# Half-contraction partial sums at the start, wide constants, activations in DRAM and new priorities in a hybrid retention and SSD layer

## The diff under test

The first loads come by halves of the contraction: the halves 0 of `xT` and of two slabs of `w_in` before the second scale slab `ada3`, and the last chunk of `xT` before `ada0` and `ada1`. For 20 of the 24 projection tiles the two halves of the contraction are summed in separate PSUM tiles; the first is copied to SBUF in float32, and the second is added to it. Diagonal constants are made in one operation for each group (10 in place of 48). The prompts' FFN activations `aT` are stored to DRAM and read back for the down projection. Each head's weights come as two loads of half the size, the output weights' scaled half through two smaller tiles. Single stages get other priorities (`LEVELS`), some loads other triggers, and the operations are scheduled once, with the waits for reused memory added behind it.

```diff
+XA, HG, EV, LB, LZ, LMB, NSF = 3, (3, 6), 3, 1.6, 1.55, 1.32, 3
-        o = Op(len(self.ops), alts, (self.level, len(self.ops)), self.tag)
+        o = Op(len(self.ops), alts, (self.level + LEVELS.get((self.tag, self.level), 0), len(self.ops)), self.tag)
...
-            self.schedule({}, cap)
+            order = self.schedule({}, cap)
...
-        order = self.schedule(extra)
...
-            deps[o.idx] = o.w | self.psdeps.get(o.idx, set())
+            deps[o.idx] = o.w | extra.get(o.idx, set()) | self.psdeps.get(o.idx, set())
...
     ada_f32(2)
-    xT_load(2, 0)
-    half_load("w_in0", w0, w_in_d[0], 0)
-    ada_f32(3)
-    P.dma(SP, cst, cf_d[:, 0:396])
-    xT_load(2, 1)
-    o_w0 = half_load("w_in0", w0, w_in_d[0], 1)
-    P.dma(SP, smalls, brow(R_SMALL, 48))
-    half_load("w_in1", w1, w_in_d[1], 0)
-    o_w1 = half_load("w_in1", w1, w_in_d[1], 1)
-    xT_load(0, 0)
-    xT_load(0, 1)
+    for q in range(2):
+        xT_load(2, q)
+        o_w0 = half_load("w_in0", w0, w_in_d[0], q)
+        if q == 0:
+            P.dma(SP, cst, cf_d[:, 0:396])
+        o_w1 = half_load("w_in1", w1, w_in_d[1], q)
+        xT_load(0, q)
+        if q == 0:
+            P.dma(SP, smalls, brow(R_SMALL, 48))
+            xT_load(1, 0)
+            ada_f32(3)
+    xT_load(1, 1)
...
-    chain = [xTo[(0, 0)], xTo[(0, 1)]]
+    chain = [xTo[(0, 1)], xTo[(1, 1)]]
...
-    xT_load(1, 0, after=[ada[0][1]])
-    xT_load(1, 1, after=[ada[1][1]])
-    chain += [xTo[(1, 0)], xTo[(1, 1)]]
...
     for ct in range(8):
-        for j in range(5):
-            ts(diagw4[:, ct, j, :], ident_f, cols[:, C_CONVW + ct * 5 + j:C_CONVW + ct * 5 + j + 1], ALU.mult, eng=(DVE, POOL))
+        tt(diagw4[:, ct, :, :], ident_f.unsqueeze(1).to_broadcast([128, 5, 128]),
+           cols[:, C_CONVW + ct * 5:C_CONVW + ct * 5 + 5].unsqueeze(2).to_broadcast([128, 5, 128]), ALU.mult, (DVE, POOL))
...
+    SPLIT = {(GA, 1, 2), (GB, 0, 0), (GB, 0, 1), (GB, 1, 0), (GB, 1, 1)}
+    LVH = (0.4, 0.45)
...
+                    if (g, i, ck) in SPLIT:
+                        P.level = LVD[(g, i)]
+                        wv = w.rearrange("p (k n) -> p k n", k=8)
+                        half = []
+                        for q in range(2):
+                            P.level = LVH[q]
+                            ps = P.ps("start")
+                            for kt in range(q * 4, q * 4 + 4):
+                                mm(ps, wv[:, kt, j * 128:(j + 1) * 128], hA3[ck][:, kt, :], kt % 4 == 0, kt % 4 == 3)
+                            half.append(ps)
+                            if q == 0:
+                                P.level = LV_EV
+                                part = P.buf("pp%d_%d" % (ct, ck), 512)
+                                cp(part, ps, (ACT, DVE))
+                        P.level = LV_EV
+                        if g == GB:
+                            tt(xb[:, 2 + ck * 512:514 + ck * 512], half[1], part, ALU.add)
+                        else:
+                            for (o_, n, c) in SEG[g]:
+                                tt(xb[:, c:c + n], half[1][:, o_:o_ + n], part[:, o_:o_ + n], ALU.add)
+                        continue
...
+                if ck == 2:
+                    spill[ft] = P.dma(SP, aT_d[:, ft * 512:ft * 512 + 512], aT[(ft, ck)])
...
-    fA = ffn("dense", 1.8, [2], "A", [[out_ops[1]], [out_ops[2]], [out_ops[3]], [tr_ops[1]], [tr_ops[2]]])
+    fA = ffn("dense", 1.8, [2], "A", [[out_ops[2]], [out_ops[3]], [tr_ops[1]]])
...
-        chain.append((tr_ops[0], fA[HG[0]], fA[HG[1]], hb[1:] and hb[1])[h])
+        chain.append((ev, fA[HG[0]], fA[HG[1]], hb[1:] and hb[1])[h])
...
+    for q in range(2):
+        b = P.buf("aR%d" % q, 11 * 512, BF16)
+        P.dma(SP, b, aT_d[:, q * 5632:(q + 1) * 5632], after=[fmm[15 + 2 * q]] + [spill[q * 11 + i] for i in range(11)])
+        for i in range(11):
+            aT[(q * 11 + i, 2)] = b[:, i * 512:(i + 1) * 512]
```

More of the change, by code:

```diff
@@ L19 @@
 ARENA = 212800
-PLACED = """282 jl 41x 1kg 1kv 1xe 11w 1vm 2no r6 190 3aa 3aa 336 bl k2 11v 1oi 0 2gk 29g bn 3aa 1h0 336 42s 11w 42r 74 74 jk 74 bl 1kw ap 75 76 74 1kb ao 1kx 1k7 k1 4va 8w w xe 74 1pf s2 1mq 3lv cg 2no 4g k2 1qa r6 bm bp bk bn 1ke 1id 26a 0 1if 24i 1h4 26a 10y bk 305 42s 1oi 484 3he 490 3ib 478 r6 190 1jb 2gk 276 2h0 4h0 3g2 4n8 3eq 2ic 1xe 4jo 43o 2t1 29g 37m 1ya 3nn 2k5 r6 110 bk 46c 0 35u 2xu 2zm 37m 25e 2r9 336 4o4 45g 1oi 34y 1if 1hg 10z 1kd 1ku 10y 190 2ua 3ur s2 1ck 4h0 3ia 3gi 3lv 1g4 276 re r6 8 0 bk bs c8 c0 0 r6 8 bk 1g4 25e 4kk 45g 1oi 1pe 2ic 4gk 478 1ky vm 4hw 3f6 1jb 2t1 4is 4sl 1xe 4z4 2j8 4mc 2vp 1jb 44k 51s 2wl 24i 4dg 4qs 4wg 4bo 49w 1g4 42s 1id 500 478 22q 1xe 4p0 490 4lg 4pw 4kk 4sl 2b9 29h 40z 51s 50w 1ic 2tx 42s 4mc 2np 52q 4f8 202 4y8 4n8 1ke r6 1a9 4vi 52o 4k4 4k7 3yb 403 3s3 49w 3nn 39e 2d1 1xe 3nn 1qa 4vi 2ut 4th 2t1 3k2 42s 52o 478 4xb 2lx 4qs 2k5 404 4bo 3yb 4ic 1h4 3ky 24i 3k2 3ur 2wl 24y 1s2 1jr 2gl 1h0 1qa 1jb 1r6 542 44k 1ke 4n8 3vn 3z7 41v 2hh 4th 32a 4mc 3ur 2t1 49w 2gk 1h4 1h6 jk 29g 1h5 1km 1jr 4k6 4k9 1kg 49w 4z4 4dg 4vk 3nn 3r7 3cy cg 39e 31e 2np 3ky 2d1 3ur 2t1 3sz s2 3tv 1ck 2te 1sy 3xf 1wi 3z7 2np 3vn 3cy 3wj 3nn 3k2 2d1 3r7 2ua 41v 2np 35u 39e 3lu 3cy 30i 3nn 3b6 3gi 3c2 32a 2yq nm 3qa 36q 4bn 11d 4cj 1jb 44k 1h0 2hh 1sy dc cw cg s2 si vm 202 1ky 31e 4f8 4z4 4qs 4ud 4vk 2id 2j9 3r7 3nn 3cy 190 3wj 1sy 1sy 2d1 1qa 2ma 2f6 14x 44k k2 24i 2bm 20y 1xe 1tu 1qa 1ky 1hd 0 jl u9 74 3ia 39e 1c1 37m 3aa 2iq 40z 3cy 14x 49v 2ua e8 4gz 3he qp 4f7 2zm 2f6 4hv 3j6 18h 4k9 4df 1c1 38i 4ar 282 4mx 4eb 2pu 4pl 4g3 e8 4s9 4ir qp 4qh 4l5 2v6 4vk 4m1 11d 36q 4nt 14x 4u1 4op 18h 4wg 4rd 46b 4xc 4t5 3du 477 483 3mq 4y8 46b 32a 4z4 48z 42r 500 3yb 2ma 2f6 2iq 2pu 74 1fl 2f6 11d hs 2gy 9s qp 10h 0 2v6 282 32a 3mq 3du n4 2f6 jk 24i n4 jk 1xe n4 jk"""
@@ L21 @@
-XA, HG = 3, (8, 12)
+LEVELS = {('blk0', 1.4): -0.05, ('blk1', 1.4): 0.02, ('blk10', 1): 0.3, ('blk11', 1): -0.1, ('blk2', 1.4): 0.02,
[4 rows of a table added]
+          ('proj1', 1): -0.3, ('ret0', 1): 0.5, ('ssd', 1): 0.02, ('ssdB', 1.4): 0.02, ('start', 0.6): 0.02,
+          ('start', 0.7): -0.02, ('z0', 1.55): 0.5, ('z1', 1.24): 0.05}
+PLACED = """51 2t 6f 2tg w 30q 20y 116 2f7 l6 1fm 20y 282 e2 18i 3ey 37u 2tm 1tu 2mc u2 1mq 6y 2mc 2tm 3be 18i 4k3 0 1 0 1 b 3m3 3 1 3 4 6w 2 2f6 x 2f7 4t0 3nw 37u 25g 3v1 3wt l6 40j 2f8 282 11e 11e e2 282 d 1 c a 6 8 3lz 4t8 11 4b8 3h 42b 7u 4u5 8q 3kf 39 4lw 4wv 3rh 4ms 3da 3t9 0 4vy 3pp 1x 2 ua 34a 278 4no 3da 4t8 be ai bu 33e 6y 45 8q 3gv 2f8 1qa 1mq 18i 2mc 2is 1fm 2tm 2pw 4ws 7u d6 2x6 4yk 4ib 3yq 49f 4b7 3m4 443 47n 39 6y 42b ca 9m 1nm 3m1 2f0 2f1 2ez 1us 21w 2mc 1r8 1yc 2f8 3gv 4gj 356 1qa ai 39 ca 11 19 3h cq ci cy ca a2 7u 9m 438 4v2 3lb 36y 3kf 1qa 1pe 4lw 3bi 3v3 3ri 7u 356 3bi 11 9m 362 1b6 1b6 39 3ce 1c2 4ok 11 39 1aa 1mq 3f2 4cz 2tg 2is 2ro 4er 3tb 3po 2y2 4b7 2p0 30q 4zg 50c 524 4xo 518 530 3in 45v 2ck 36y be 3m2 25g 4k4 25g 4v0 3gu 11 2y2 2dg 8q 3lb 6f 16q n4 2ec 1r6 2ee 4p0 4pw 4qs 1r6 1yc 3bi 31m 1fm 1r8 1yc n6 3yq 49g 45w 4pg 3nw 47o 11 4r8 3wx 4k4 444 4no 3v4 4no 4gj 4t8 3tb 3bi 4ib 3wx 3ri 3m4 3gv 3nw 3f2 4r8 3in 3da 3pp 4pg 4lw 4k4 0 1pe 2d l6 1x 2n8 2f8 2mc 2ze 30q 2zu 2o4 2yy 45 2eg m2 6f 11 1oi 3kf 1mq 4vw 4t8 4u4 45 31m 1oi 2zu 18i u3 u4 2ex 2ey u2 2ew m2 my mz 6w 2tm 2y2 2pw 1yc 21w 31m n6 1fm qq 8q 1r8 qq 1us 21w n6 2ic 1r8 2hg 1yc 2gk n6 1pe 290 11 1yc 1x 1r8 9m 2f8 l6 1yc 11 1r8 1x 2f8 l6 2kk 9m 1mq 45 2f8 d6 2kk l6 2tf 39 290 0 2pv 3k 2f7 6f 45 1x 0 4l 4l 1us 96 8q 2hw 2h0 2fo 8q 4er 4cz 4no 33e 2v8 0 4ro 4v0 2kk 2y2 2lg 2fo 2j8 4k4 2is 290 qq 1us 21w n6 qq 290 11e n6 1mq 18i 1c2 290 343 30j 2wz 2tf 2mb 3b7 2ir 1r8 1du be 7u 40z 3xf ii 44z 2dg 0 46r 3yb qq 47n 3z7 n6 4ab 403 ua 49f 443 14y 4cz 45v xu 4er 2ck 11e 4hf 48j 74 4j7 4b7 ii 4lv 4c3 ua 3wj 4dv 14y 4uc 4fn xu 4mr 4gj qq 4w4 4ib n6 4sk 4kz 18i 4x0 4nn 11e 4ro 4tg 3lv 4xw 4v8 3pf 4ys 4k3 1ky 3qb 3r7 3sz 284 3pf 2f7 3er 3ib jk 0 1ky 1aa n6 18i 1c2 0 1yc wy 1du n6 9s 2pv 37n 3lv 1us 1nm 1r8 n6 gw 9s dc gw 9s dc gw"""
@@ L190, in dma @@
         o.nbytes = int(v.shape[0]) * fsize(v) * 4
+        if not isinstance(in_, View) and in_.dtype == BF16 or not isinstance(out, View) and out.dtype == BF16:
+            o.nbytes //= 2
         return o
@@ L249, in schedule @@
         order = {e: [] for e in ENGS}
-        srv = [0.0]
+        srv = [4.0]
         cur_tab = [None]
@@ L412, in schedule @@
                 s0 = max(srv[0], st + 1.3)
-                srv[0] = s0 + o.nbytes / (290e3 if e == POOL else 350e3)
+                srv[0] = s0 + o.nbytes / (290e3 if e == POOL else 318e3)
                 o.fin = srv[0] + (0.7 if st < 60 else 3.0)
@@ L525, in emit @@
         extra = None
-        for cap, slacks in ((None, (1.0,)), (204000, (3.0, 1.0)), (196000, (3.0, 1.0)), (188000, (3.0, 1.0, 0.0)), (180000, (1.0, 0.0))):
-            self.schedule({}, cap)
+        for cap, slacks in ((None, (0.2,)), (204000, (3.0, 1.0)), (196000, (3.0, 1.0)), (188000, (3.0, 1.0, 0.0)), (180000, (1.0, 0.0))):
+            order = self.schedule({}, cap)
```

(59 more changed lines are left out.)

## The computation

```python
sh1, sc1, g1, sh2, sc2, g2 = split(silu(cond) @ w_ada + b_ada, 6)
h = x * (1 + sc1) + sh1
q, k, v, g, z, xbc, dt = split(h @ w_in)
o_ret = silu(g) * rms_norm(bidirectional_retention(q, k, v))     # 4 heads of 128
xs, B, C = split(silu(depthwise_conv5(xbc)))                     # 1024 channels
o_ssd = rms_norm((bidirectional_ssd(xs, B, C, dt) + d_skip * xs) * silu(z)) * ssd_norm_w
x = LN1(ALPHA * x + g1 * (concat(o_ret, o_ssd) @ w_out))
h2 = x * (1 + sc2) + sh2
x = LN2(ALPHA * x + g2 * ((silu(h2 @ w_gate) * (h2 @ w_up)) @ w_down))
# outputs: x of both groups, and the prompts' final retention and SSD states
```

## Where the time went without the edit

| what | value |
|---|---|
| time, median of 3 | 744.7 us (744.3 to 745.71) |
| the profiled execution's own time | 746.01 us |
| its span on the slowest core (core 6) | 745.0 us (cores 733.4 to 745.0) |
| TensorE busy | 673.2 us, 90% |
| VectorE, ScalarE, GpSimd busy | 383.4, 335.4, 350.1 us |
| DMA | 97.15 MB, 130 GB/s on average |
| chain that ended last, by engine | PE 71%, DMA 12%, issue 5%, POOL 4%, ACT 3%, DVE 3% |

### Its profile

One profiled execution on the slowest core, in us unless ns is written; L12 is line 12 of the kernel. 1 busy time (PEld: TensorE's weight loads), 2 busy tenths in 40 slices (PEclk: granted clock), 3 DMA queues, 4 the chain that ended last, 5 costly groups with the idle time before them and its releaser, 6 DMA issues.

```text
span 745.0 us, 13131 instructions; the slowest of 8 cores (733.4 to 745.0 us)
## 1 busy us (share of the span) xinstructions
PE 673.2 (90%) x4169; PEld 346.0 (46%) x4248; DVE 383.4 (51%) x810; ACT 335.4 (45%) x513; POOL 350.1 (47%) x400
## 2 busy tenths in 40 slices
PE   0578999979797999998999999999999999999994
PEld 0224754655364555444566445444444444444441
DVE  2545368862578488487666587212121122375454
ACT  2345774777376756684776527211111110131212
POOL 1551334521114787565875122577473000198765
PEclk9779899999898999999999999999999999999998
DMA  8989994698947135764508438677479744012112
GB/s 240 328 185 192 155 159 89 88 234 231 243 127 180 27 71 99 135 115 93 94 1 226 115 106 165 123 129 130 103 167 163 189 94 78 1 57 85 58 57 85
DMA packets 21780, 97.15 MB, mean 130 GB/s; under 512 B 2624, under 2 KB 3904, under 8 KB 15824
## 3 DMA queue, kind: packets, MB, share of 16 engines
q0 software_dynamic: 10080, 49.83, 39.1%
q1 hardware_dynamic: 11632, 46.47, 18.7%
HBM read 133.51 MB, written 12.60 MB: 196 GB/s over the span
## 4 chain that ended last, share of the span: by engine, by line
PE 71%; DMA 12%; issue 5%; POOL 4%; ACT 3%; DVE 3%; SPq 1%; DVEq 0%; POOLq 0%; ACTq 0%
PE psum L698 71%; DMA arena<-w_ada 7%; ACT arena L723 3%; DMA arena<-w_out 2%; DMA wo_scaled<-arena 2%; POOL arena L752 2%; POOL arena L746 2%; DVE arena L746 1%; DMA arena<-xT 1%; PE psum L701 1%; DVE arena L771 1%; SPq L187 1%; ACT L723 0%; DVE arena L760 0%; DVE arena L780 0%
## 5 line engine op out<-in xcount | busy, mean ns | idle before, releaser
L698 PE MATMUL psum<-arena 128*128 128x512 bf16 (+6 forms) x4073 | 662.5, 318 | 59.8 <-ACT arena L723 31.0
L698 PEld LDWEIGHTS psum<-arena 128*128 128x128 bf16 (+1 forms) x4152 | 335.4, 100 | 384.2 <-issue 108.0
L746 POOL TENSOR_TENSOR arena<-arena 128x512 f32<-128x512 f32 (+4 forms) x213 | 267.3, 1270 | 150.2 <-DVE arena L754 70.1
L723 ACT ACTIVATE arena<-psum 128x512 bf16<-128x512 f32 (+2 forms) x205 | 117.9, 583 | 199.9 <-PE psum L698 182.8
L723 ACT ACTIVATE arena<-arena 128x512 bf16<-128x512 f32 (+8 forms) x159 | 110.5, 719 | 171.5 <-DVE arena L760 92.0
L746 DVE TENSOR_TENSOR arena<-arena,psum 128x512 bf16<-128x512 bf16 (+1 forms) x120 | 80.8, 684 | 138.3 <-PE psum L698 131.4
L746 DVE TENSOR_TENSOR arena<-psum,arena 128x512 f32<-128x512 f32 (+4 forms) x158 | 98.1, 640 | 76.1 <-PE psum L698 66.8
L723 ACT ACT_TABLE_LOAD x58 | 74.4, 1283 | 20.6 <-PE psum L698 12.6
L187 POOL DMA_DIRECT2D arena<-w_gu x44 | 25.7, 585 | 93.7 <-PE psum L698 79.2
L746 DVE TENSOR_TENSOR arena<-arena 128x1 f32<-128x1 f32 (+8 forms) x102 | 44.7, 447 | 30.4 <-POOL arena L746 15.0
L760 DVE SCALAR_TENSOR_TENSOR arena<-arena 128x512 f32<-128x512 f32 (+1 forms) x72 | 47.0, 660 | 10.3 <-DMA arena<-x 5.2
(11 more groups left out here) (20 smaller groups left out, 77.6 us busy)
## 6 DMA issues: line engine op xcount, KB each, us to landing
arena<-w_gu POOLq DMA_DIRECT2D x44, 512.0 KB, 7.0
arena<-w_ada POOLq DMA_DIRECT2D x10, 1024.0 KB, 11.7
arena<-w_in POOLq DMA_DIRECT2D x9, 1024.0 KB, 11.1
arena<-xT SPq DMA_DIRECT2D x6, 1024.0 KB, 25.8
arena<-x SPq DMA_DIRECT2D x12, 512.0 KB, 11.0
arena<-w_down POOLq DMA_DIRECT2D x4, 1408.0 KB, 13.9
y<-arena SPq DMA_DIRECT2D x11, 512.0 KB, 2.6
arena<-w_ada SPq DMA_DIRECT2D x4, 1024.0 KB, 18.4
```

The lines of the kernel that those rows point to most:

```text
L698: return P.add({PE: (c, lambda e: e.matmul(R(out), lhsT=R(lhsT), rhs=R(rhs), start=start, stop=stop))}, [lhsT, rhs], [out])
L723: fn = lambda e: e.activation(out=R(out), in_=R(in_), func=func, **{k: R(v) for k, v in kw.items()})
L746: fn = lambda e: e.tensor_tensor(out=R(out), in0=R(in0), in1=R(in1), op=op)
```

## On the chip

New time over old: 0.9695, so faster.

The changed kernel takes 722.5 us (median of 4 runs, 721.82 to 723.43) against 745.21 us of the kernel before in the same comparison: a ratio of 0.9695, 95% interval 0.9675 to 0.9714, so 22.7 us less. The forecast was 733 us with a range of 718 to 746.

A forecast was written before the change was run, and what follows sets the result against it. The prediction took the order of loading to bound the first 80 us, with TensorE nearly always busy from 450 us on. Of 16 us idle and some clock it kept 12: 744.7 - 12, about 733 us, range 718 to 746.

The forecast's parts named there:

- The forecast's term for the start: First 80 us: early half contractions fill most of 15.9 us idle on TensorE; of 16 us and some clock, 12 kept.
- the clock, which the forecast had as "some": At the start: early work keeps TensorE's granted clock up; counted only as some clock beside 16 us of idle.
- the convolutions wait for the shift until 66 to 70 us: At the start: convolutions still wait for the shift slabs at about 66 to 70 us, as these start no earlier.
- counting everything behind the start as nothing: Behind the start: priorities and the prompts' activations in DRAM counted as zero, with a wide uncertainty.
- The way to a slower kernel: In the middle: priorities and single schedule cost TensorE 20 us of stalls, giving 752 us; chance of slower 0.20.
- The later slabs: Load chain behind the shift slabs: later slabs come some 6 us sooner, as the last input tile moves ahead.
- The feared longer wait at 160 to 240 us: At 160 to 200 us TensorE loses 6.6 us behind the output weights; earlier arrival there can become a longer wait.
- their stretch on POOL only partly on the path: On POOL: wide constants shorten a stretch only partly on the path; no size of its own given.

## Review

### Why the prediction was right in direction and too small

The main cause of the gain is the start, as forecast: with the new order of the first loads and the 20 tiles summed in two halves, and nothing else, the kernel took 730.58 us against 743.75 us, 13.2 of the 22.7 us. At the first matmuls on the shift slabs (the shift matmuls, which every convolution waits for) 192 projection matmuls were done in place of 124, and the granted clock was 1.00 from 26 to 60 us.

- The forecast's term for the start was 12 us: 16 us of idle time and some clock, not all of it kept. The mechanism was right. That 13.2 us came out so near to 12 is in part luck: in that run TensorE's idle time over 0 to 80 us fell by only 6.1 us (34.5 to 28.4, mean of the cores), because a new hole opened behind 60 us. The lower clock cost 4.3 us less there (6.2 to 2.0, counted while TensorE was busy), and the rest came behind 80 us.
- In the changed kernel the first 80 us gave 9.8 us of idle time (34.5 to 24.7) and 2.5 us of clock (6.2 to 3.7), 12.3 us together. So the clock, which the forecast had as "some", is a fifth of what the start gave.
- Both parts of the edit are needed with the order that TensorE had: with the new loads but whole tiles the kernel took 741.34 us, and TensorE waited 18.5 us for weight casts on POOL.
- That the convolutions wait for the shift until 66 to 70 us was nearly right: the shift matmuls start at 70.7 us after and 73.9 us before. The gain is what is done before them.
- The step that failed is counting everything behind the start as nothing, the priorities and the prompts' activations in DRAM among it. From 80 to 450 us idle time fell by 7.5 us (17.4 to 9.9) and the cost of the clock by 2.6 us (6.1 to 3.5): by estimate about 10 us that the forecast did not have. Only a part of it was run by itself: with the changed kernel's order of work up to 150 us on top of loads and halves, the time was 727.48 us, about 3 us less than with loads and halves alone, on another chip and with overlapping intervals, so likely and not certain. That order no longer holds TensorE for 4.7 us behind the projection of `z`, whose weights had not landed, ahead of work that was ready.
- The way to a slower kernel, stalls of 20 us in the middle by the new priorities, did not come: idle time there fell.
- The later slabs were expected some 6 us sooner, and this was about right: POOL issues the last weight slab of group A's heads at 111.4 us before, 104.5 us with loads and halves alone, and 103.1 us in the changed kernel. The first output-weight load, which hangs on the work of group A's second head, comes 18 us sooner (148.1, 138.6 and 130.0 us). The feared longer wait at 160 to 240 us did not come: idle time there fell from 8.1 to 5.8 us.
- Such a give-back is real all the same. Adding the wide constants to loads and halves made the start 2.4 us better and the kernel 4.1 us slower (734.68 us), with 4.7 us more idle time between 160 and 240 us. Whether the constants or the new addresses of the tiles did it is open.
- The wide constants alone gave nothing that can be told (741.44 us, ratio 0.9982, 0.9961 to 1.0003), as forecast, which had their stretch on POOL only partly on the path. The wait moved from POOL to VectorE.

The DMA issues on POOL that the point on the slabs rests on (start, duration, engine and operation; `w_in` and `w_h` are the head weights before and after), first before and then after:

```profile
111.38 0.59 POOL L187 DMA_DIRECT2D arena<-w_in  x1
148.11 0.64 POOL L187 DMA_DIRECT2D arena<-w_out  x1 [1.21 <-DMA arena<-w_ada]
```

```profile
103.12 1.05 POOL L194 DMA_DIRECT2D arena<-w_h  x2 [5.60 <-DMA arena<-w_h]
129.99 0.64 POOL L194 DMA_DIRECT2D arena<-w_out  x1
```

The last 5 us, from 727.5 to 722.5, stay open (6.7 us, when each gain is taken against its own run of the kernel before). The trace puts them at 160 to 240 us (9.8 to 5.8 us idle) and 240 to 450 us (5.9 to 3.1 us). Wide constants, activations in DRAM, split head weights, triggers and the later order all differ there; none was run by itself on top of that order.

### What to carry to other kernels

When the first loads bound the start, load the same half of the contraction of everything, and give the engine tiles that it can half finish: loading in that order alone was worth little here, where the old tile order still tied TensorE to one operand. Look at what stands next in each engine's order when early work is used up, since a ready engine behind one late operand gives part of the gain back. Measure a gain at the start in the stretches behind it too: in one run 2.4 us less idle time at the start came with a kernel 4.1 us slower.

### What the runs showed of the hardware

A pause of TensorE costs more than its length. In the kernel before it is nearly idle from 30 to 35 us (3 matmuls) and mostly from 70 to 75 us, and both stretches of work behind these run at the lower clock (columns: span, busy and instruction count of TensorE, its weight loads, VectorE, ScalarE and POOL, then granted clock, DMA share and GB/s):

```profile
30.00:35.00 5.00, 0.88 (x3) 0.53 (x5) 4.20 (x16) 2.59 (x6) 5.00 (x8) 0.50 0.98 321
35.00:40.00 5.00, 5.00 (x14) 1.69 (x12) 2.62 (x10) 1.90 (x5) 5.00 (x9) 0.54 1.01 338
...
70.00:75.00 5.00, 1.54 (x41) 1.26 (x39) 3.90 (x11) 3.34 (x6) 2.20 (x7) 0.87 1.09 172
75.00:80.00 5.00, 5.00 (x43) 3.56 (x42) 2.04 (x7) 4.97 (x8) 5.00 (x34) 0.50 1.00 146
```

A granted clock of 0.50 is the 1.2 GHz level of the two, 1.00 the 2.4 GHz level. The Trainium skill, page "TensorE: Matmul & The Clock Gate", Part 1, says that the throttled state is the default and that activity releases it; these rows agree, with 0.50 to 0.54 behind the idle stretches and 1.00 again between 50 and 70 us. The chance to keep the clock up by feeding half contractions is a part of the gain that idle time alone does not show.

The 1.00 that this view gives for the first 20 us or so is no measurement: the traces have no clock record before 22 to 27 us. The matmuls tell it. In the kernel before, 10 of 128x512 fit into 4 us at the beginning, and 19 later:

```profile
21.00:25.00 4.00, 4.00 (x10) 1.35 (x10) 0.69 (x1) 1.06 (x1) 0.00 (x0) 1.00 0.97 328
52.00:56.00 4.00, 3.95 (x19) 1.86 (x19) 2.65 (x7) 2.26 (x5) 0.00 (x0) 1.00 1.01 147
```
